# Key pages from the third group on are issued by GpSimd, between the value pages, in place of SyncE

**Trace summary.** The page is one execution under the profiler, slowest core; times in us unless marked ns, Lnnn a source line. Parts: engine busy times, 40 slices in busy tenths (PEclk is TensorE's granted clock), DMA queues, the critical chain, the costliest instruction groups (busy, mean ns, idle before and its releaser), DMA issues.

```text
span 711.2 us, 15042 instructions
## 1 busy us (share of the span) xinstructions
PE 650.3 (91%) x5034; PEld 374.0 (53%) x5034; DVE 503.9 (71%) x1099; ACT 326.8 (46%) x1111; POOL 203.4 (29%) x332
## 2 busy tenths in 40 slices
PE   4989999999999988999998989988899999699994
PEld 3545444454444444566654557664366778563441
DVE  0213369999999997878879788785647785856435
ACT  3214640124467625676766666755933446320000
POOL 1640003214699841333333332322000004540000
PEclk8897999999999998999999999999889999989998
DMA  9920042316051056899998889984200038102411
GB/s 271 318 83 1 2 151 93 120 37 207 1 189 26 1 148 208 285 352 374 362 330 304 285 308 355 377 310 132 74 2 1 3 126 276 30 2 83 153 44 44
DMA packets 61773, 114.98 MB, mean 162 GB/s; under 512 B 8722, under 2 KB 22115, under 8 KB 61699
## 3 DMA queue, kind: packets, MB, share of 16 engines
q1 hardware_dynamic: 33506, 55.35, 23.8%
q0 software_dynamic: 12608, 40.67, 16.5%
q10 hardware_dynamic: 15584, 18.02, 7.8%
HBM read 106.01 MB, written 7.23 MB: 159 GB/s over the span
## 4 chain that ended last, share of the span: by engine, by line
PE 63%; DVE 15%; ACT 9%; issue 5%; DMA 4%; ACTq 1%; POOL 1%; SPq 1%; DVEq 0%; POOLq 0%
PE banks L596 18%; PE banks L1117 8%; PE banks L854 7%; ACT arena L1330 4%; DVE wbuf L1605 3%; PE banks L816 3%; DMA arena<-in_cache_k 3%; PE banks L784 2%; PE banks L925 2%; PE banks L956 2%; PE banks L734 2%; PE banks L680 2%; DVE arena L1610 2%; DMA arena<-in_x_prompt 2%; PE banks L938 1%
## 5 line engine op out<-in xcount | busy, mean ns | idle before, releaser
L596 PE MATMUL banks<-wbuf,xT 128*128 128x512 f32 (+1 forms) x448 | 144.9, 519 | 0.0
L1330 ACT COPY arena<-banks 32x64 f32<-32x64 f32 x512 | 104.2, 204 | 46.0 <-PE banks L805 32.9
L358 POOL DMA_DIRECT2D arena<-in_cache_v x128 | 70.0, 547 | 166.4 <-issue 166.4
L854 PE MATMUL banks<-wbuf,xT 128*128 128x512 f32 (+1 forms) x288 | 107.9, 552 | 0.0
L596 PEld LDWEIGHTS banks<-wbuf,xT 128*128 128x128 f32 (+1 forms) x448 | 64.7, 171 | 74.1 <-issue 68.7
L1605 DVE STREAM_TRANSPOSE wbuf<-arena 128x1024 f32<-128x1024 f32 x64 | 75.5, 1218 | 4.7 <-DMA arena<-in_cache_k 4.6
L1587 DVE MAX8 small<-arena 64x8 f32<-64x2112 f32 x32 | 75.1, 2348 | 1.3
L1589 DVE MATCH_REPLACE8 arena<-small,arena 64x2112 f32<-64x2112 f32 x32 | 74.7, 2334 | 0.0
L840 PE MATMUL banks<-xT,arena 128*128 128x288 f32 x256 | 66.4, 412 | 0.0
L854 PEld LDWEIGHTS banks<-wbuf,xT 128*128 128x128 f32 (+1 forms) x288 | 41.7, 178 | 40.5 <-issue 36.9
L840 PEld LDWEIGHTS banks<-xT,arena 128*128 128x128 f32 x256 | 47.3, 190 | 14.6 <-issue 2.4
(11 more groups left out here) (263 smaller groups left out, 1046.8 us busy)
## 6 DMA issues: line engine op xcount, KB each, us to landing
arena<-in_cache_k SPq DMA_DIRECT2D x128, 256.0 KB, 4.6
arena<-in_cache_v POOLq DMA_DIRECT2D x128, 256.0 KB, 4.7
wbuf<-in_w_in ACTq DMA_DIRECT2D x4, 2048.0 KB, 9.4
wbuf<-in_w_in SPq DMA_DIRECT2D x2, 2048.0 KB, 17.7
arena<-in_w_in ACTq DMA_DIRECT2D x8, 512.0 KB, 9.4
wbuf<-in_w_in ACTq DMA_DIRECT2D x16, 256.0 KB, 5.9
arena<-in_x_prompt SPq DMA_DIRECT2D x4, 512.0 KB, 4.1
wbuf<-in_w_out SPq DMA_DIRECT2D x1, 2048.0 KB, 7.8
```

The costliest lines, as they stand in the source:

```text
L358: e.dma_start(buf[n % 2][:, i, :], cache[bass.ds(pg, 1), 0].rearrange("a p h d -> p (a h d)")).then_inc(arrived[n % 2], 16)
L596: mm = pe.matmul(psum[a * NS:a * NS + ROWS[t], n % PB, 0:w // split], xT[:, c, t * P:t * P + ROWS[t]], wbuf[:, WB[g], c, a * w // split:(a ...
L854: mm = pe.matmul(psum[a * NS:a * NS + ROWS[t], bank, 0:512 // split], xT[:, c, t * P:t * P + ROWS[t]], wbuf[:, WB[g], c, a * 512 // split: ...
L1330: nc.scalar.copy(by_page[32 * b:32 * b + 32, i], turned_p[32 * i:32 * i + 32, b]).then_inc(p_ev, 1)
```

**Starting point.**

| | before |
|---|---|
| time, median of 3 runs | 706.89 us |
| the profiled execution's own time | 712.84 us |
| its span in the profile | 711.2 us |
| TensorE busy | 650.3 us (91%) |
| VectorE busy | 503.9 us (71%) |
| ScalarE busy | 326.8 us (46%) |
| GpSimd busy | 203.4 us (29%) |
| key loads | 128 of 256 KB, issued by SyncE |
| value loads | 128 of 256 KB, issued by GpSimd |

**Task.**

```python
def dsa_sample(q, k, v, qi, ki, wi, cache_k, cache_v, cache_kidx, page_table, layer):
    ...
    scores = indexer_scores(qi, wi, ki_all, qpos, kpos)
    _, sel = lax.top_k(scores, topk)
    ...
    kg = jnp.where(from_past, cache_k[phys, layer, off], gather(k, n_sel))
    vg = jnp.where(from_past, cache_v[phys, layer, off], gather(v, n_sel))
    return attend_selected(q, kg, vg, valid)

def attend_selected(q, kg, vg, valid):
    logits = einsum('bthd,btkhd->bhtk', q, kg) * (B_DH ** -0.5)
    p = softmax(where(valid, logits, -inf))
    return einsum('bhtk,btkhd->bthd', p, vg)
```

**Change tried.** Only the first two groups of key pages are still issued by SyncE, with semaphores of their own. The key pages of group m + 2 are issued by GpSimd right behind the value pages of group m, under the same wait as before (the transposes of group m are done). The order of GpSimd's loop is thus v(0), k(2), v(1), k(3), ... v(29), k(31), v(30), v(31).

```diff
-        k_in, v_in = sems("k_in", 2), sems("v_in", 2)
+        k_first, k_in, v_in = sems("k_first", 2), sems("k_in", 2), sems("v_in", 2)
...
-                page_loads(sp, cache_k, k_buf, k_in, 0)
-                page_loads(sp, cache_k, k_buf, k_in, 1)
+                page_loads(sp, cache_k, k_buf, k_first, 0)
+                page_loads(sp, cache_k, k_buf, k_first, 1)
...
-                for n in range(2, NG):
-                    sp.wait_ge(kg_ok, 2 * (n - 1))
-                    page_loads(sp, cache_k, k_buf, k_in, n)
...
                 def turn_keys(n):
-                    dve.wait_ge(k_in[n % 2], 64 * (n // 2) + 64)
+                    if n < 2:
+                        dve.wait_ge(k_first[n], 64)
+                    else:
+                        dve.wait_ge(k_in[n % 2], 64 * (n // 2))
...
                 for m in range(NG):
                     if m >= 2:
                         pool.wait_ge(v_free, m - 1)
                     if m == 1:
                         pool.wait_ge(turned_new, 1)
                     page_loads(pool, cache_v, v_buf, v_in, m)
+                    if m + 2 < NG:
+                        pool.wait_ge(kg_ok, 2 * (m + 1))
+                        page_loads(pool, cache_k, k_buf, k_in, m + 2)
```

**After the run.** Run time went up by 9.3%.

The kernel takes 773.61 us after the change, against 707.49 us before, medians of 10 runs each; the ratio is 1.0928 with a 95% interval of 1.0886 to 1.097. It became slower by 66 us. The profiled execution after took 772.24 us, with a span of 770.6 us.

A forecast was written before the change was run, and what follows sets the result against it. GpSimd's issuing was taken to bound the loop: from about 279 us, 28 groups of 9.2 to 9.4 us, then the last key page's landing, put the last transpose 59 to 65 us later; with 61 us taken, 768 us, range 754 to 785.

The forecast's parts named there:

- main step: GpSimd's loop: eight page loads a group take 9.4 us and do not fit into 7.13 us; slower: 0.95.
- The step of 1.15 us: GpSimd's issuing: the first eight value loads have nothing to wait for, and still start 1.18 us apart.
- The way named in which the time would not have risen: GpSimd's loads: 0.6 us is pacing or overlaps, eight take 4.4 us, time about 705 us; within 0.5%: 0.03.
- What the step is made of: Each GpSimd load: 0.55 us of issue and about 0.6 us ahead for reading the page number and starting the next.
- longest circle: Loop over groups: GpSimd's issuing of v(m), k(m+2), v(m+1), k(m+3), in order, sets the period; eight loads take 9.4 us.
- The sum: Whole kernel: the last transpose starts 59 to 65 us later, taken as 61 us; 768 us predicted.
- the group, taken as 9.2 to 9.4 us: GpSimd's loop: 28 groups (m = 2 to 29) of this length end the key issue at 537 to 543 us.
- The last transpose: End of the key work: starts near 541 to 548 us in place of 482.6, 59 to 65 us later.
- The third group's value loads: Start of the 28 groups: still go out at about 279 us, released by the first group's value products.
- The last key page: End of GpSimd's key issue: lands some 4.7 us after its issue.
- The 17 us from the last transpose to the last value product: End of the loop: may shrink by some microseconds, as TensorE is less crowded; what follows is moved as a whole.

**Why the prediction was right in its main step, and which terms were off.**

**What made the kernel slower.** One engine must now issue eight page loads in each group, and a load costs it 1.15 us from one start to the next: its queue reads the page number into a register, works out the address and starts the load, one after the other. That is 9.2 us in a loop that turned in about 7.1 us before (four value loads every 7.13 us from 330 to 485 us of the span). Shown by leaving out the reads: with four page numbers read once ahead of the loop and used for all loads, on the same queue and in the same order, the step fell to 0.54 us and the kernel to 709.83 us, a ratio of 1.0016 to the time before (0.9977 to 1.0055). Shown also not to be GpSimd's alone: with the same order on SyncE the step was 1.10 us, the group 8.83 us, and the kernel took 760.75 us.

**The step of 1.15 us is the engine's own, and not pacing by the transfers.** The prediction read it from eight loads that wait for nothing, 1.18 us apart on average. After the change the steps were 1.15 us, and loads landed in 3.4 us where they had taken 4.6, so the transfers had room. The way named in which the time would not have risen, that the 0.6 us between two loads are pacing by the transfers or overlap with something and eight loads take 4.4 us, did not come about: eight took 9.2 us, and 4.3 only without the reads.

**What the step is made of was told wrongly.** The prediction put it together from 0.55 us of issue and 0.6 us ahead of it for reading the number and starting the next load. In the trace the read of the next number starts with the issue (in one step after the change at 441.33 and 441.34 us) and runs beside it; the read and the register instructions behind it take 0.66 us, and 0.49 us without an instruction or a wait in the profile follow before the load starts. The sum of the step was right all the same, since it had been measured from start to start.

A page of the Trainium skill, "DMA: Bandwidth & Descriptors", section "Latency and other measured facts", gives a floor of about 600 ns for `tensor_load`, the instruction by which the number is read. The trace differs: the instruction's own row has a median of 0.289 us on GpSimd, and 0.283 us at the least. The 0.61 us that the step lost without the reads lie near the page's figure, but the register instructions behind the read went with it.

**GpSimd becomes the loop's longest circle.** This came out as forecast: its steps go on without a pause, and the transposes, which had waited 4.6 us in all for key pages, waited 77.9 us. Issuing the keys of a group ahead of the values changed who waits (15.4 us for keys, 54.0 us for values) and not the time, 773.96 us.

**The sum.** Forecast were 768 us, 61 us more than before, in a range from 754 to 785; measured were 773.61, 66 us more. The term that was mis-sized most is the group, taken as 9.2 to 9.4 us: from the third group's first value load at 274.87 us to the end of the last key step, 541.69 + 1.15, there are 28 groups of 9.57 us. Undisturbed ones take 9.20; the rest are single gaps of 0.7 to 1.1 us in place of 0.6, and two of 3.1 us, over the loop. This term was too small by 5 to 10 us.

The last transpose was to start between 541 and 548 us, and started at 546.1. That is in part luck, as other terms made up for the group. The third group's value loads started 4 us earlier than in the profile before (274.87 in place of 278.95), and 3.4 us of this is that GpSimd's first load was as much earlier (253.06 in place of 256.48). The last key page landed 3.25 us after its issue and not 4.7; the last transpose, the second half of its group, started 1.2 us after the first half, which the sum left out.

The 17 us from the last transpose to the last value product, which the prediction let shrink by some microseconds as TensorE is less crowded, hardly shrank: 562.5 - 546.1 = 16.4, and 16.9 before. This step failed because of what TensorE has in its order there: in both kernels one piece of the input projection stands ahead of the value products on the chain that ended last, with 7.06 us each time (first before, then after):

```profile
486.61 7.06 PE banks L854 x16
```

```profile
548.84 7.06 PE banks L850 x16
```

**What the prediction did not say, and a run showed.** Having six loads a group on average isn't enough to be safe, though six steps of 1.15 us are 6.9 us and less than 7.13. With the keys of odd groups back on SyncE the kernel took 741.79 us, half of the loss, because groups with eight and four loads don't even out through two buffers of each kind: in each four groups one group of keys came late (7 waits of the transposes, 31.7 us in all).

**What to carry to other kernels.**

Count an issuing engine's work per turn of the loop in starts, from one load to the next, and not in busy time: a load with an address from a table costs the read of the number and the start of the load, 1.15 us here on GpSimd, though only 0.55 us count as busy. GpSimd was busy for 35% of the span and had no room in the loop. Two streams of such loads belong on two engines, as long as one engine's steps add up to more than the loop takes; and where loads are uneven from turn to turn, the longest turns have to fit (deeper buffers were not tried). Before page loads are moved at all, look at what waits for them: here the transposes waited 4.6 us in all for key pages, and more than that was not to be gained from earlier ones.

**What was not expected of the hardware.**

TensorE's granted clock fell in the slower loop. In the stretch from 300 to 480 us, TensorE was busy for 166.51 us before the change and for 139.03 us after it, and the mean granted clock was 1.00 before (2.4 GHz throughout) and 0.91 after, so that part of the stretch ran at 1.2 GHz. These are the windows of before and after (engine busy us and counts, then clock, DMA share, GB/s):

```profile
300.00:480.00 180.00, 166.51 (x2173) 110.86 (x2162) 149.54 (x378) 123.35 (x576) 55.18 (x101) 1.00 0.96 335
```

```profile
300.00:480.00 180.00, 139.03 (x1593) 87.75 (x1589) 112.40 (x281) 93.72 (x436) 82.06 (x151) 0.91 0.81 249
```

With page numbers read once the clock of this stretch was 1.00 again, with TensorE busy for 165.99 us. The busy time alone doesn't order the clocks: with all pages on SyncE TensorE was busy for 138.52 us at a clock of 0.95, with the keys of odd groups on SyncE for 154.10 us at 0.91. The lower clock follows the loss and isn't its cause, as GpSimd's steps ran on almost without waiting for TensorE (3.5 us in the whole loop).

Twice in the loop after the change GpSimd stood still for 3.1 us between two loads of one group, with no wait that the profile shows:

```profile
388.76 0.55 POOL L358 DMA_DIRECT2D arena<-in_cache_v  x1 [0.61 <-issue]
392.44 0.55 POOL L358 DMA_DIRECT2D arena<-in_cache_v  x1 [3.13 <-issue]
```

In the chain the gap lies behind the read of the number and its register instructions, where other steps have 0.49 us (start us, us, what):

```profile
388.74 0.29 POOLq L357
...
389.37 0.03 POOLq L358
389.40 3.03 issue
392.42 0.29 POOLq L357
```

The gaps go by the count of loads and not by the time or the order: they stand ahead of the 114th and the 218th of GpSimd's page loads, and with keys issued ahead of values ahead of the same two, with 3.13 us each (at 393.51 and 517.15 us). They do not hang on the reads either: with page numbers read once they stand ahead of the 114th and the 219th, with 2.50 and 2.79 us. Before the change the 114th load, the second of its group, has one too, of 3.77 us at 468.04 us. What GpSimd does there stays open; after the change the two are worth some 5 us of the loop.
